# A fifth seven-product quad in the key twos of a hybrid mLSTM and sparse-attention layer, placed first

**Trace summary.** How to read it: one execution, slowest core, us unless ns; L and a number is a source line. 1 busy time by engine, 2 the same in 40 slices (tenths; PEclk the granted TensorE clock), 3 DMA queues, 4 the chain that set the end, 5 groups by cost and what they waited for, 6 DMA issues and landing times.

```text
span 1738.3 us, 22191 instructions
## 1 busy us (share of the span) xinstructions
PE 1725.9 (99%) x7964; PEld 1432.5 (82%) x7964; DVE 1360.0 (78%) x1681; ACT 962.5 (55%) x1272; POOL 20.0 (1%) x33
## 2 busy tenths in 40 slices
PE   9999999999999999999999999999999999999997
PEld 7888888888888888888888888888888888888886
DVE  7557786687967777778887888788878888888876
ACT  7545554555546666655565556555655565464643
POOL 0000000000000000000000000000000000000000
PEclk9999999999999999999999999999999999999999
DMA  9657666565664444456656665666566656666674
GB/s 384 243 176 240 208 206 204 185 212 192 211 210 145 153 158 146 143 171 217 208 184 205 217 206 186 209 215 205 185 210 213 210 184 226 206 224 202 225 257 182
DMA packets 98335, 354.77 MB, mean 204 GB/s; under 512 B 10688, under 2 KB 11200, under 8 KB 97472
## 3 DMA queue, kind: packets, MB, share of 16 engines
q1 hardware_dynamic: 94480, 336.96, 58.4%
q10 hardware_dynamic: 3760, 16.52, 2.7%
HBM read 347.67 MB, written 5.77 MB: 203 GB/s over the span
## 4 chain that ended last, share of the span: by engine, by line
PE 95%; DVE 2%; ACT 1%; issue 1%; DVEq 0%; POOLq 0%; ACTq 0%; POOL 0%
PE acc_a L770 12%; PE acc_a L771 12%; PE acc_a L772 12%; PE acc_b L770 12%; PE acc_b L772 12%; PE acc_b L771 11%; PE bank_xy L771 4%; PE bank_xy L772 4%; PE bank_xy L770 4%; PE bank_z L770 2%; PE bank_z L771 2%; PE bank_z L772 2%; PE bank_v L770 2%; PE bank_v L771 2%; PE bank_v L772 2%
## 5 line engine op out<-in xcount | busy, mean ns | idle before, releaser
L1825 DVE TENSOR_TENSOR w_split<-w_raw,w_split 128x1024 fp32r<-128x1024 f32 x471 | 575.4, 1228 | 236.4 <-ACT w_split L1303 232.0
L1303 ACT ACTIVATE w_split<-w_raw 128x1024 fp32r<-128x1024 f32 x470 | 494.4, 1058 | 388.3 <-PE acc_b L772 176.5
L770 PE MATMUL acc_a<-w_split,lhs_hi 128*128 128x512 f32 x892 | 350.7, 393 | 0.0
L772 PE MATMUL acc_a<-w_split,lhs_lo 128*128 128x512 f32 x892 | 347.9, 390 | 0.0
L771 PE MATMUL acc_a<-w_split,lhs_hi 128*128 128x512 f32 x892 | 347.7, 390 | 0.0
L770 PE MATMUL acc_b<-w_split,lhs_hi 128*128 128x512 f32 x814 | 320.2, 393 | 0.0
L772 PE MATMUL acc_b<-w_split,lhs_lo 128*128 128x512 f32 x814 | 317.2, 390 | 0.0
L771 PE MATMUL acc_b<-w_split,lhs_hi 128*128 128x512 f32 x814 | 316.9, 389 | 0.0
L772 PEld LDWEIGHTS acc_a<-w_split,lhs_lo 128*128 128x128 f32 x892 | 167.4, 188 | 35.5
L770 PEld LDWEIGHTS acc_a<-w_split,lhs_hi 128*128 128x128 f32 x892 | 167.6, 188 | 32.4 <-DVE w_split L1825 1.0
L771 PEld LDWEIGHTS acc_a<-w_split,lhs_hi 128*128 128x128 f32 x892 | 167.6, 188 | 30.7
(11 more groups left out here) (492 smaller groups left out, 2235.6 us busy)
## 6 DMA issues: line engine op xcount, KB each, us to landing
w_raw<-in_w_all SPq DMA_DIRECT2D x614, 512.0 KB
m_s_lo<-s_lo_kept ACTq DMA_DIRECT2D x4, 1536.0 KB, 7.5
wide<-in_x SPq DMA_DIRECT2D x8, 512.0 KB, 10.4
xres<-in_x ACTq DMA_DIRECT2D x8, 512.0 KB, 5.0
out_y<-wide SPq DMA_DIRECT2D x8, 512.0 KB, 3.6
gained_x<-in_x_cols_first SPq DMA_DIRECT2D x6, 512.0 KB, 7.6
toe<-in_toe_bias ACTq DMA_DIRECT2D x4, 512.0 KB, 6.3
gain_f<-in_final_norm_gain ACTq DMA_DIRECT2D x1, 2048.0 KB, 9.4
```

Source lines behind the costliest of these rows:

```text
L770: pe.matmul(dst, a[0], b[0], start=start, stop=False)
L772: return pe.matmul(dst, a[1], b[0], start=False, stop=stop)
L1303: act.activation(w_hi[:, cols], w_raw[:, cols], ACT.Copy).then_inc(hi_done, 1)
L1825: dve.tensor_tensor(w_lo[:, cols], w_raw[:, cols], w_hi[:, cols].bitcast(F32), ALU.subtract).then_inc(lo_done, 1)
```

**Timings so far.**

| | before |
|---|---|
| median of 3 runs | 1740.49 us (1740.07 to 1740.75) |
| profiled execution, its own time | 1740.11 us |
| span of the profile | 1738.3 us |
| granted TensorE clock, mean | 0.998 |
| TensorE (PE) busy | 1725.9 us, 99% |
| VectorE (DVE) busy | 1360.0 us, 78% |
| ScalarE (ACT) busy | 962.5 us, 55% |
| DMA, mean | 204 GB/s |

**Task.**

```python
h = _rmsnorm(x, norm_gain)
proj = h @ w_in                       # (256, 4096) @ (4096, IN_COLS), float32
(m_q, m_k, m_v, m_o, m_z, m_i, m_f, a_q, ck, cv, sk, sv, wk, wv, a_gate, a_z) = jnp.split(proj, split_points, axis=-1)
qk = jax.nn.silu(_causal_conv(jnp.concatenate([m_q, m_k], axis=-1), w_conv))
...
h_m = _mlstm(mq, mk, mv, i_pre, f_pre)
h_m = jax.nn.sigmoid(m_o) * h_m
...                                    # norm of h_m, its SiLU gate with m_z
o_a = _nsa(...)
x = x + jnp.concatenate([y_m, o_a * jax.nn.silu(a_z)], axis=-1) @ w_out
return _rmsnorm(x, final_norm_gain)
```

**Modification.** The three key twos have five quads in place of four. The order of their steps changes: before, four plain steps of block 0 came first, and the quads stood at steps 4, 8, 12 and 16; after, the quads stand at steps 0, 4, 8, 12 and 16, with two plain steps between them, and three plain steps of block 0 follow in place of two. VectorE's own sums of block 1 of the gates two move from step 0 of the key two to step 31 of the gates two, and the own sums of block 0 of the key two from step 20 to step 21 (with them ScalarE's scaling of the keys, from 21 to 22). The weights are laid out in the new order.

```diff
-FEW_V = 4
+FEW_V = 5
...
 def keys_first(quads):
 
     lead, steps = list(range(quads, PAIRS)), []
-    steps += [(lead.pop(0), 0) for _ in range(max(2, PAIRS - 3 * quads))]
     for c in range(quads):
         steps += [(c, 0), (c, 1)]
-        steps += [(lead.pop(0), 0) for _ in range(min(2, len(lead)))]
+        if c < quads - 1:
+            steps += [(lead.pop(0), 0) for _ in range(2)]
     return tuple(steps + [(c, 0) for c in lead] + [(c, 1) for c in range(quads, PAIRS)])
...
-OWN_KEYS = 20
+OWN_GATE = 31
+OWN_KEYS = 21
...
                 def gates_at(o, z, y):
-                    return ((0, lambda: own_sums(gates_two(h), 1)), (o, output_gate), (z, silu_gate),
-                            (y, head_output))
-
-                two_pieces = ((SCORES, scores), (SCORES + 1, values_lo), (SCORES + 1, scores_lo),
+                    return ((o, output_gate), (z, silu_gate), (y, head_output))
+
+                two_pieces = ((SCORES, scores), (OWN_GATE, lambda: own_sums(gates_two(h), 1)), (SCORES + 1, values_lo), (SCORES + 1, scores_lo),
                               (NUMERATOR + 1, lambda: normalise(0)),
                               (NUMERATOR + 1, lambda: normalise(1)),
                               *sums_at(gates_two(h), SUMS_GATES, SUMS_GATES + 2))
```

**Forecast.** TensorE was taken to bound the kernel where the change acts. Stalls of 2.0 us less 0.68 us saved gave 1.35 us per key two, with handovers about 4.3 us for three: 1744.8 us, range 1741.5 to 1748.5.

**After the run.** Run time stayed within half a per cent, up by 0.35%.

The changed kernel takes 1746.09 us (median of 8 runs, 1745.73 to 1747.89) against 1740.08 us for the kernel before: 6.0 us more, a ratio of 1.0035 with a 95% interval of 1.0024 to 1.0046. The forecast was 1744.8 us, slower, in a range of 1741.5 to 1748.5.

What follows compares the result with a forecast made beforehand.

Steps and rivals of the forecast that it cites:

- The saving: In TensorE's stream, a quad costs 21 matmuls in place of 24: 0.68 us per key two, 2.0 us in all.
- The first wait: At the first head's crossing, TensorE stalls 0.9 us until VectorE ends two shared sums behind the quad's preparation, at 869.7.
- The second wait: Nine matmuls further, TensorE stands from 871.8 until VectorE's first own sum of block 1 ends about 872.9: another 1.1 us.
- handovers: Added to the 1.35 us per key two at the crossing, they bring the loss to about 4.3 us for three.
- Beyond the crossing, little: Elsewhere little was expected: own sums and key scaling one step later still fit in front of the transposes; no size given.
- The other side: At the crossing, shared sums precede the quad's preparation, nothing stalls, only 2.0 us show: 1738.5 us; chance within 0.2%: 0.32.

**Why the prediction was right.**

A head's projection runs in two stages of 32 steps, the gates two and then the key two. A quad is a pair of steps done in 21 matmuls in place of 24; at the end of a stage VectorE frees the banks that its quads share by four shared sums, and the accumulators of its two column blocks by own sums.

The kernel became 6.0 us slower (1740.08 to 1746.09 us) because the key two's first quad stands at its opening: at this crossing from the gates two to the key two, TensorE arrives before VectorE has freed the shared banks and the second block's accumulators, and loses 2.07 us in each of three heads, 6.2 us. With VectorE's order alone altered, so that it freed them in time, the losses at the crossing were gone. A further 0.5 us a head is lost at the quad of step 8 of the key two, and the fifth quad saves 0.68 us a head; together this makes 5.7 of the 6.0 us.

- *The saving, 3 x 3 matmuls at 0.227 us, 2.0 us.* Nine matmuls are gone from the page. The run with four quads, the first still at step 0, stands 2.7 us above the changed kernel (1748.79 us, with an interval of some 2.7 us either way), which agrees; the count and the spacing of matmuls carry this term.
- *The first wait, 0.9 us, on the shared sums behind the quad's preparation.* Measured from start to start: 0.92 us in the first head. The sum had VectorE done with the preparation at 868.34 and with the shared sums at 869.7; the trace after shows 868.43 as the start of the third sum and 869.84 as the end of the fourth. The two late shared sums, 1.4 us together, ran only behind the preparation, though their operands had been ready at 860.4, when the second sum ended, and though VectorE then stood idle for 1.10 us, waiting for ScalarE, in front of the preparation's first subtraction. With all four sums placed ahead of the preparation, the third started right behind the second. The Trainium skill, "PSUM — Partial Sum Buffer", section "Engine vs sequencer instructions", says that the queues of ScalarE, VectorE and GpSimd are strictly first in, first out; the trace of VectorE agrees.
- *The second wait, 1.1 us, on the own sums of block 1.* Measured 0.85 us. The prediction put the two waits at 2.0 us and left some 0.1 us a head to handovers (2.0 less 0.68 is 1.32, which it gave as 1.35); measured were 1.77 us, and 0.3 us more in the matmuls behind the released ones, 0.1 us of it at the second matmul after each wait. The waits were right in kind and order; that 2.1 us forecast meet 2.07 us measured is in part luck, since the two errors cancel.
- *Beyond the crossing, little.* The prediction's reason was that own sums and key scaling one step later still fit in front of the transposes; it did not follow VectorE on to the quad of step 8. This step was too small by about 0.5 us a head, 1.5 us of the 1.7 us by which the measured loss of 6.0 us exceeds the forecast 4.3 us. There was no slack at that quad: before the change TensorE was already 0.7 us a head late there from start to start, 2.1 us in all, of which the list of waits shows 0.8. VectorE's lag of 2.1 us at the output gate (879.36 us before, 881.46 after) passed through squares, GpSimd and tanh into the splits of this quad, which stand behind the tanh in ScalarE's program; TensorE itself came only 1.56 us later. With the tanh taken one step later in the changed kernel, and nothing else altered, the time fell from 1746.1 to 1742.3 us and the waits there were gone.
- *The other side: with the shared sums ahead of the preparation nothing stalls and 1738.5 us result.* The kernel itself did not do so; made to do so, by order alone, it took 1742.9 us. The crossing's 6.2 us were gone, but TensorE then came to the quad of step 8 earlier than the chain through the output gate, and lost 2.1 us a head there in place of 1.2. Only with both, the order and the later tanh, did the five quads run without a listed wait, at 1737.3 us. That run also sheds the 0.7 us a head that the kernel before loses at its own quad of step 8, so not all of its 2.8 us are the fifth quad's; the kernel before with the later tanh was not run.
- *What was ruled out.* The moved sums alone took 1739.5 us, no different from before. The fifth quad's added VectorE work is not the cause either: with four quads from step 0, and VectorE's busy time back at 1360.7 us, the kernel took 1748.8 us with the same waits, and with five quads and both pieces of order mended no wait is listed. With the five quads behind two plain steps it took 1744.0 us: the crossing's waits were gone there too, but the gate pieces kept their step numbers and the tanh then held two plain splits. That placement with a later tanh was not tried.

**What to carry to other kernels.**

When work on a saturated engine is made cheaper at a seam between two stages, look there for what it now needs first, and count what the helper engine must finish, in its program's order, before it can release it: here 0.68 us saved a head met 2.07 us of waiting. Before calling a wait the price, follow the same helper engine to its next meeting with the saturated one; a lag that is only moved out of the first wait comes back at the next (6.2 us removed, 3.2 us gained). Look at that meeting for slack from start to start of the saturated engine's instructions, since the list of waits shows less than is lost. Pieces that wait on a slow chain belong behind, not ahead of, the work that the saturated engine needs next in the same queue: moving one tanh behind such work was worth 3.8 us here.

**What the runs showed of the hardware.**

The list of waits shows less than TensorE loses. At the first head's crossing two waits are listed as 0.76 and 0.68 us, but the released matmuls start 0.92 and 0.85 us late, and the matmul behind each of them starts 0.33 us after it in place of 0.227. In all 2.07 us are lost there, and the list (2.3 + 2.0 us for three heads) shows only 4.3 of the 6.2 us. A quad's preparation took VectorE the same time in the two places compared, as the prediction had counted on: from the first subtraction to the end of the last, 6.40 us at the opening (862.11 to 868.51) and 6.40 us at step 4 of the kernel before (873.04 to 879.44).
